# Last head of the memory attention in another order, query panels split ahead, GpSimd's low parts in two pieces

### Which function is being tuned?

```python
def memory_attention(h, mem_n, w_q, w_kv, w_o, q_norm, k_norm):   # h = rms_norm(x, norm_mem_q)
    q = rms_norm((h @ w_q).reshape(b, s, MEM_HEADS, MEM_HEAD_DIM), q_norm)      # 4 heads of 256
    kv = (mem_n @ w_kv).reshape(b, m, 2, MEM_HEADS, MEM_HEAD_DIM)               # 256 memory rows
    k = rms_norm(kv[:, :, 0], k_norm)
    v = kv[:, :, 1]
    sc = jnp.einsum('bqhd,bkhd->bhqk', q, k) * (MEM_HEAD_DIM ** -0.5)
    p = jax.nn.softmax(sc, axis=-1)
    o = jnp.einsum('bhqk,bkhd->bqhd', p, v).reshape(b, s, D_MODEL)
    return o @ w_o                                                              # added to x
```

### What was edited?

- The high parts of query panels 0, 1 and 2 (numbers 36, 37 and 38 of the ring's count) are made by ScalarE at the end of the mixer stage; the low part of panel 0 is made there too. Panel 2 goes to a buffer of its own (`third`). Before, GpSimd made both parts of panels 0 and 1, and panel 2 went to `parts[0]`.
- Loads of the memory stage wait for the low part of the slot's last panel (`splits`) in place of its product.
- In the last head, panel 10 joins 8 and 9 ahead of the last two input tiles, with the banks 0, 1 and 4; panels 10 and 11 have buffers of their own (`cross_parts`). The high copies of input tiles 0 to 3 are made in head 2, of 4 and 5 between the copies of head 3; VectorE's low copies of tiles 0 to 2 come before its work of head 3, and TensorE's order in the last head is another.
- GpSimd writes many low parts in two instructions of half the panel each (`pieces=2`): mixer panels from 8 on, memory panels 1 to 8, all 16 of NSA, and ML's from 6 on.

```diff
@@ -280,6 +280,9 @@
...
         cross_high, cross_low = hid_r[:, 8:16, :], hid_r[:, 0:8, :]
+        cross_parts = {10: bigr[:, 0:4, :].rearrange("p (c a) (b n) -> p c (a b) n", c=2, n=P),
+                       11: hid_r[:, 16:20, :].rearrange("p (c a) (b n) -> p c (a b) n", c=2, n=P)}
+        cross_bank = [0, 1, 4, 1, 0, 1, 0, 1]
         memt = memh_r[:, :, :].rearrange("p (a b) m -> p a (b m)", b=2)
@@ -424,7 +427,7 @@
...
                     for p in range(16):
-                        sp.wait_ge(products, n.at("products", p + 1 - RING))
+                        sp.wait_ge(splits, n.at("splits", p + 1 - RING))
                         src = w8[panel[8] + (6 * (p // 2) + 2 + p % 2 if p < 8 else 16 + p)]
@@ -531,7 +534,7 @@
...
 
-            def split(nth, j, product=None, kt=KD, load=1, halves=False, pair=None):
+            def split(nth, j, product=None, kt=KD, load=1, halves=False, pieces=1, pair=None):
 
@@ -547,6 +550,12 @@
...
                     w, high, low = w[:, 4:kt, :], high[:, 4:kt, :], low[:, 4:kt, :]
+                step = kt // pieces
+                for at in range(0, kt - step, step):
+                    some = slice(at, at + step)
+                    pool.tensor_tensor(low[:, some, :], w[:, some, :], high[:, some, :].bitcast(F32), ALU.subtract)
+                if pieces > 1:
+                    w, high, low = (t[:, kt - step:kt, :] for t in (w, high, low))
                 pool.tensor_tensor(low, w, high.bitcast(F32), ALU.subtract).then_inc(splits, 1)
@@ -613,7 +622,7 @@
...
             for p in range(30):
-                split(p, p % RING, "act" if 10 <= p < 28 else p - 2 if p < 2 else p - 1, load=1 + p // RING)
+                split(p, p % RING, "act" if 10 <= p < 28 else p - 2 if p < 2 else p - 1, load=1 + p // RING, pieces=2 if p >= 8 else 1)
             for a, k in enumerate(LATE[3:]):
@@ -624,20 +633,25 @@
...
                 add_square(p - 30, p % 2)
+            split(36, 36 % RING, "act")
             add_square(6, 0)
...
             n.past(QUERY_RAW)
-            for p in range(10):
-                split(p, p % RING, "act" if p >= 2 else p - 1, load=1 + p // RING)
+            for p in range(1, 9):
+                split(p, p % RING, "act", pair=third if p == 2 else None, pieces=2)
             for a in range(3):
...
                                    ALU.subtract).then_inc(plows, 1)
+            for p in range(9, 12):
+                split(p, p % RING, "act", pair=cross_parts.get(p))
             clear_sum(0)
             pool.wait_ge(cleared, n.at("cleared", 1))
-            for p in range(10, 16):
-                split(p, p % RING, "act")
-                add_square(p - 10, p % 2)
+            for k in range(6):
+                if k not in (2, 3):
+                    p = k + 12 if k < 2 else k + 10
+                    split(p, p % RING, "act")
+                add_square(k, k % 2)
             ffn_split(0, n.at("highs", MEMA["highs"]))
@@ -653,10 +667,10 @@
...
             for p in range(16):
-                split(p, p % RING, p - 1, load=1 + p // RING)
+                split(p, p % RING, p - 1, load=1 + p // RING, pieces=2)
             n.past(NSA)
             for p in range(16):
-                split(p, p % RING, "act" if p >= 6 else p - 1, load=1 + p // RING)
+                split(p, p % RING, "act" if p >= 6 else p - 1, load=1 + p // RING, pieces=2 if p >= 6 else 1)
             n.past(ML)
@@ -1238,6 +1252,10 @@
...
                 out, (high, low) = bank[p % 2 if p else 7][:, :], (parts[p % 2][:, c, :, :] for c in range(2))
+                if p == 11:
+                    high, low = (cross_parts[p][:, c, :, :] for c in range(2))
+                if p == 2:
+                    high, low = (third[:, c, :, :] for c in range(2))
                 if a == 0:
@@ -1303,10 +1321,10 @@
...
 
-                out, (high, low) = bank[p % 2][:, :], (parts[p % 2][:, c, :, :] for c in range(2))
+                out, (high, low) = bank[cross_bank[p - 8]][:, :], (cross_parts.get(p, parts[p % 2])[:, c, :, :] for c in range(2))
                 if a == 0 and not low_parts:
                     pe.wait_ge(splits, n.at("splits", p + 1))
-                    emptied(p % 2, p // 2)
+                    emptied(cross_bank[p - 8], HEADS)
                 for k in range(a, b):
@@ -1359,24 +1377,25 @@
...
             h = HEADS - 1
+            finished(8, 0, 4)
             query_sums(h)
-            finished(8, 0, 3)
+            finished(8, 4, 6)
             spread(h)
-            finished(8, 3, 6)
+            finished(8, 0, 6, True)
             memory_scores(h, 0)
-            finished(9, 0, 2)
             memory_scores(h, 1)
-            finished(9, 2, 5)
+            finished(9, 0, 6)
             turn_pair(h, 0)
-            finished(9, 5, 6)
-            finished(8, 0, 6, True)
+            finished(9, 0, 6, True)
             turn_pair(h, 1)
-            finished(9, 0, 6, True)
+            finished(10, 0, 4)
             memory_out(h, 0)
             memory_out(h, 1)
-            last_pair(8)
-            last_pair(9)
-            for p in range(10, 16):
+            finished(10, 4, 6)
+            finished(10, 0, 6, True)
+            for p in range(8, 11):
+                last_pair(p)
+            for p in range(11, 16):
                 query(p, 0, 24)
@@ -2299,29 +2318,30 @@
...
             root_table()
+            high_part(36, 36 % RING, 35, load=1 + 36 // RING)
             x_square(KD - 2)
             raw_tile(KD - 2, G_MEMQ)
+            high_part(37, 37 % RING, 36, load=1 + 37 // RING)
             act.wait_ge(xs, n.at("xs", KD))
...
             x_square(KD - 1)
+            act.wait_ge(loaded[38 % RING], 16 * n.at(f"loads{38 % RING}", 1 + 38 // RING))
+            act.activation(third[:, 0, :, :], slot[38 % RING][:, :, :], ACT.Copy).then_inc(highs, 1)
             n.past(MIX)
...
 
-            def query_tiles(h):
-
-                for c in range(2):
-                    p = 2 * h + c
-                    act.wait_ge(products, n.at("products", p + 1))
-                    if c == 0 and h >= 1:
-                        act.wait_ge(stats, n.at("stats", h))
-                    made_in = bank[c if p else 7][:, :]
-                    made = act.activation(sqh[:, c, :], made_in, ACT.Square)
-                    if c == 1:
-                        made.then_inc(sqs, 1)
-                    copy((qs, ks)[h % 2][:, c, :], made_in, c, gqk[:, c:c + 1])
-                    dense_high(p + 2, 2)
-                head_root(h)
+            def query_tile(h, c):
+
+                p = 2 * h + c
+                act.wait_ge(products, n.at("products", p + 1))
+                if c == 0 and h >= 1:
+                    act.wait_ge(stats, n.at("stats", h))
+                made_in = bank[c if p else 7][:, :]
+                made = act.activation(sqh[:, c, :], made_in, ACT.Square)
+                if c == 1:
+                    made.then_inc(sqs, 1)
+                copy((qs, ks)[h % 2][:, c, :], made_in, c, gqk[:, c:c + 1])
 
@@ -2338,30 +2358,56 @@
...
 
+            def place_out(h, c):
+
+                act.wait_ge(outs, n.at("outs", 2 * h + c + 1))
+                copy(hid[:, 2 * h + c, :], bank[(7, 2)[c]][:, :], (7, 2)[c])
+
+            def cross_tile(k):
+
+                b = (7, 2)[k % 2]
+                act.wait_ge(free[b], n.at(f"free{b}", k // 2 + 1))
+                high_tile(k, cross_high)
+
             for h in range(HEADS):
-                query_tiles(h)
-                if h == HEADS - 1:
-                    for k in range(3):
-                        high_tile(k, cross_high)
+                last = h == HEADS - 1
+                root_table()
+                query_tile(h, 0)
                 if h >= 1:
-                    for c in range(2):
-                        act.wait_ge(outs, n.at("outs", 2 * h - 1 + c))
-                        copy(hid[:, 2 * h - 2 + c, :], bank[(7, 2)[c]][:, :], (7, 2)[c])
-                if h == HEADS - 1:
-                    for k in range(3, 6):
-                        b = (7, 2)[k % 2]
-                        act.wait_ge(free[b], n.at(f"free{b}", k // 2 + 1))
-                        high_tile(k, cross_high)
+                    dense_high(2 * h + 2, 3)
+                if last:
+                    place_out(h - 1, 0)
+                    place_out(h - 1, 1)
+                query_tile(h, 1)
+                if last:
+                    cross_tile(4)
+                    cross_tile(5)
+                dense_high(2 * h + 3, 3)
+                head_root(h)
+                if 1 <= h < HEADS - 1:
+                    place_out(h - 1, 0)
+                    place_out(h - 1, 1)
+                if last:
+                    for p in (10, 11):
+                        act.wait_ge(loaded[p % RING], 16 * n.at(f"loads{p % RING}", 1 + p // RING))
+                        act.activation(cross_parts[p][:, 0, :, :], slot[p % RING][:, :, :], ACT.Copy).then_inc(highs, 1)
                 memory_exponentials(h, 0)
```

(17 more changed lines are left out.)

### What did one profiled run look like?

The page is one execution under the profiler, slowest core; times in us unless marked ns, Lnnn a source line. Parts: engine busy times, 40 slices in busy tenths (PEclk is TensorE's granted clock), DMA queues, the critical chain, the costliest instruction groups (busy, mean ns, idle before and its releaser), DMA issues.

```text
span 2420.6 us, 28377 instructions
## 1 busy us (share of the span) xinstructions
PE 2339.9 (97%) x10720; PEld 1838.6 (76%) x10720; DVE 899.1 (37%) x1464; ACT 870.8 (36%) x1548; POOL 1024.1 (42%) x506
## 2 busy tenths in 40 slices
PE   7999999999999899999999999999999998999998
PEld 6888887877777688888867655577778877888886
DVE  5443324034522235443231566735431122333411
ACT  4222335155534432223322355635432234222233
POOL 3444458722351444444533422042344443444445
PEclk9999999999999999999999999999999998999999
DMA  4333334322121223333341111021123231233232
GB/s 173 95 95 95 94 97 149 113 70 74 48 87 44 71 95 95 96 93 93 100 139 44 57 40 32 14 61 61 48 87 95 91 96 60 96 96 96 86 96 96
DMA packets 76444, 204.12 MB, mean 84 GB/s; under 512 B 7232, under 2 KB 26176, under 8 KB 75968
## 3 DMA queue, kind: packets, MB, share of 16 engines
q1 hardware_dynamic: 72832, 191.92, 25.7%
q10 hardware_dynamic: 3520, 10.97, 1.3%
HBM read 199.71 MB, written 2.10 MB: 83 GB/s over the span
## 4 chain that ended last, share of the span: by engine, by line
PE 88%; DVE 5%; ACT 3%; POOL 2%; issue 1%; ACTq 0%; DMA 0%; DVEq 0%; POOLq 0%
PE bank L725 15%; PE bank L732 15%; PE bank L726 15%; PE bank L1027 4%; PE bank L1256 3%; PE bank L1870 3%; PE bank L1871 3%; PE bank L1875 3%; PE bank L1537 3%; PE bank L1673 2%; PE bank L1599 2%; PE bank L1626 2%; PE bank L1608 1%; POOL parts L550 1%; PE bank L1553 1%
## 5 line engine op out<-in xcount | busy, mean ns | idle before, releaser
L550 POOL TENSOR_TENSOR parts<-slot,parts 128x1024 fp32r<-128x1024 f32 (+3 forms) x321 | 701.5, 2186 | 872.3 <-ACT parts L1953 868.9
L725 PE MATMUL bank<-hhi,parts 128*128 128x512 f32 x1440 | 561.6, 390 | 5.6 <-POOL parts L550 2.9
L726 PE MATMUL bank<-hhi,parts 128*128 128x512 f32 x1440 | 560.4, 389 | 0.0
L1953 ACT ACTIVATE parts<-slot 128x1024 fp32r<-128x1024 f32 (+2 forms) x282 | 273.0, 969 | 784.0 <-PE bank L732 734.1
L732 PE MATMUL bank<-hlo,parts 128*128 128x512 f32 x1440 | 357.3, 389 | 0.1
L725 PEld LDWEIGHTS bank<-hhi,parts 128*128 128x128 f32 x1440 | 270.3, 188 | 67.1 <-issue 6.4
L732 PEld LDWEIGHTS bank<-hlo,parts 128*128 128x128 f32 x1440 | 270.3, 188 | 56.8 <-DVE hlo L2792 0.8
L726 PEld LDWEIGHTS bank<-hhi,parts 128*128 128x128 f32 x1440 | 270.4, 188 | 55.4
L544 POOL TENSOR_TENSOR parts<-slot,lanes 128x1024 fp32r<-128x1024 f32 x44 | 87.6, 1991 | 310.2 <-PE bank L1537 150.8
L2744 DVE TENSOR_TENSOR silu<-silu,rinv 128x512 f32<-128x512 f32 x66 | 152.0, 2302 | 60.4 <-ACT silu L1996 60.4
L2742 DVE TENSOR_TENSOR ex<-bank,rinv 128x512 f32<-128x512 f32 x66 | 45.5, 690 | 234.1 <-PE bank L732 229.0
(11 more groups left out here) (526 smaller groups left out, 3841.7 us busy)
## 6 DMA issues: line engine op xcount, KB each, us to landing
slot<-w SPq DMA_DIRECT2D x264, 512.0 KB, 3.5
slot<-w SPq DMA_DIRECT2D x88, 256.0 KB, 2.7
slot<-w SPq DMA_DIRECT2D x48, 448.0 KB, 3.2
hid<-w SPq DMA_DIRECT2D x8, 512.0 KB, 3.5
x<-xT ACTq DMA_DIRECT2D x4, 512.0 KB, 9.8
hid<-headtab ACTq DMA_DIRECT2D x8, 256.0 KB, 3.7
big<-cmpw ACTq DMA_DIRECT2D x1, 2048.0 KB, 8.2
hid<-w SPq DMA_DIRECT2D x8, 256.0 KB, 2.6
```

The source lines that it names most:

```text
L550: pool.tensor_tensor(low, w, high.bitcast(F32), ALU.subtract).then_inc(splits, 1)
L725: pe.matmul(out, high[:, k, :], mhi[:, k, :], start=(start and k == 0), stop=False)
L726: pe.matmul(out, low[:, k, :], mhi[:, k, :], start=False, stop=False)
L1953: act.activation(parts[nth % 2][:, 0, 0:kt, :], slot[j][:, 0:kt, :], ACT.Copy).then_inc(highs, 1)
```

### What were the times without the change?

| | |
|---|---|
| time, median of 3 | 2424.87 us (2422.16 to 2425.39) |
| profiled execution | 2422.4 us, span 2420.6 us |
| TensorE matmul (PE) | 2339.9 us busy, 97% |
| TensorE weight load (PEld) | 1838.6 us, 76% |
| GpSimd (POOL) | 1024.1 us, 42% |
| VectorE (DVE) | 899.1 us, 37% |
| ScalarE (ACT) | 870.8 us, 36% |
| granted TensorE clock, mean | 0.984 of full speed |

### What happened to the run time?

Change in run time: -0.92%.

The changed kernel takes 2402.44 us (median of 4, 2401.29 to 2403.53), where the kernel before takes 2424.99 us beside it: ratio 0.9908, 95% interval [0.9896, 0.992]. That is 22.5 us less. The forecast was 2411 us with 2403 to 2419 as its range.

What follows compares the result with a forecast made beforehand. TensorE was taken to bound the memory-attention stage; 10 us of waits, 4 us of clock and 1 us from halved low parts sum to 15 us, less 1 us for new waits: 2411 us, range 2403 to 2419.

Steps and rivals of the forecast that it cites:

- That the waits lie on the path and go: Memory-attention stage: TensorE's waits add up to 11.2 us, and the change removes 10 us of them.
- 1 us for new ones: Taken off the gain for waits that the new order makes.
- The clock term: Memory-attention stage: low clock in three stretches costs 6.7 us at most; 4 us counted as given back.
- The premise that the low clock comes behind idle time: Memory-attention stage: low clock came behind TensorE's idle time; 4 us returns, since another pause may call it up elsewhere.
- Two instructions for a low part: VectorE operations overlapping GpSimd's low parts seem held until these end; halves shrink the stall: 1 us gained, with doubt.
- The other side: Late input tiles, last-head waits for GpSimd, low clock elsewhere, extra instructions delaying panels: 2426 us; chance of slower 0.04.
- Two of the ways to a slower time: ScalarE's two added high parts delay the last input tiles; the last head waits for GpSimd's three low tiles before panel 9.
- The other two: The low clock returns at another place; the extra instructions delay panels elsewhere.

### Why was the prediction right in its direction and too small in size?

**Main cause.** TensorE bounds the memory-attention stage, and the change took away the pauses that stood in it. The stage shrank from 153.4 to 136.3 us, and 1.8 us more went just ahead of it. Of the 17.1 us, 6.9 us are idle time and gaps; the larger part, 10.2 us, is TensorE running the same matmuls at 2.4 GHz where it had been granted 1.2 GHz, for 17.0 us at or behind pauses and for 3.4 us behind none. With query panel 2 alone put back into the shared buffer, one wait of 2.96 us returned, the granted clock was 0.74 in the 20 us around it, and the stage was 7.4 us longer. That is one pair of profiles. By the mean clocks of all executions at most 5 to 8 us of the whole gain are clock, and the other 13 to 14 us are time at full clock, most of it these waits and, in NSA, VectorE's shorter stalls.

**That the waits lie on the path and go.** Right in kind. The forecast took 10 of 11.2 us of TensorE's waits as removed, in and just ahead of the stage. The last head's 1.7, 0.7, 0.7 and 2.3 us and the 2.8 us for panel 2 did go, but four waits of 0.85 to 1.04 us for GpSimd's low parts remained or came anew, 3.9 us in all. The kernel before has 11.7 us of waits with the two smallest counted, so the net was 7.8 us, where the forecast had 10 less 1 us for new ones. Query panel 1 and output panel 8, which the forecast had as split beforehand, are still waited for by 0.85 and 1.03 us. Part of these waits is the halves: with whole low parts they were 3.0 us and the stage was 1.0 us shorter. The larger part of those at panels 4 and 6, the first of the third and fourth head, is a step that the forecast did not price. The change has ScalarE load its table for the square root (`root_table()`, 1.28 us) ahead of the head's copies, and with it the high part of the next panel, on which GpSimd's low part waits, comes later. ScalarE ahead of panel 4, changed kernel:

```profile
730.79 1.28 ACT L1943 ACT_TABLE_LOAD   x1
...
733.24 1.05 ACT L1972 ACTIVATE parts<-slot 128x1024 fp32r<-128x1024 f32 x1
```

and with the last head, ScalarE's order in it included, as before:

```profile
733.88 1.07 ACT L1962 ACTIVATE parts<-slot 128x1024 fp32r<-128x1024 f32 x1
...
740.25 1.28 ACT L2202 ACT_TABLE_LOAD   x1
```

Counted from the start of the last value products ahead of panel 4, the high part begins after 1.87 us in the first (731.37 us) and after 0.34 us in the second (733.54 us), where the table is loaded after it. With this order panels 4 and 6 had no wait at all, though their low parts were in halves.

**The clock term. This is the step that failed.** The forecast priced the low clock at 6.7 us at most, from three stretches (0.89, 0.86 and 0.95), and gave back 4, on the ground that another pause might call it up elsewhere. Two things were wrong. It left out two stretches at half clock of the same stage, at 771.6 and at 822.8 us, 1.7 us each, so that the stage had 10.2 us to give; and it halved what it had counted. In the profile of the changed kernel the clock was 1.00 in the whole stage, 10.2 us back in place of 4. The premise that the low clock comes behind idle time held for 8.5 of the 10.2 us: the stretch at 771.6 us had no pause ahead of it. The doubt was not baseless, as a second profile of the same changed kernel lost 3.4 us to the clock in the stage again, and the next stage lost 1.7 us more to it than before. Even so 6.8 us of the stage's clock loss stayed away in the worse of the two profiles. With 10.2 us for the term, the forecast would have been 2405 us.

**Two instructions for a low part.** The forecast gave this 1 us, with doubt, because few of the long VectorE operations are waited for. This term too was too small: NSA's attention part went from 244.8 to 241.6 us, and with whole low parts in the changed kernel it was 244.9 us. Less the 1.0 us that the halves cost in the memory stage, 2 to 3 us remain. Enough of these operations are waited for. TensorE's waits in that part for VectorE's scaling of the probabilities, kernel before and then changed kernel (total us, times, longest):

```profile
PE bank L1608 <- DVE ex L3185: 4.5, 5, 1.8
PE bank L1608 <- DVE o_sb L3185: 3.5, 3, 1.6
```

```profile
PE bank L1627 <- DVE ex L3231: 3.3, 4, 1.8
...
PE bank L1627 <- DVE o_sb L3231: 0.5, 2, 0.3
```

They fell from 8.0 to 3.8 us, and were 7.7 us with whole low parts in the changed kernel. The mechanism was as supposed. These are VectorE and GpSimd in the mixer, kernel before (start us, us, instruction):

```profile
640.21 2.39 DVE L2914 TENSOR_SCALAR ex<-ex,lanes 128x384 f32<-128x384 f32 x1
642.63 0.62 DVE L2918 SCALAR_TENSOR_TENSOR o_sb<-ex,lanes 128x384 f32<-128x384 f32 x1
...
640.03 2.35 POOL L550 TENSOR_TENSOR parts<-slot,parts 128x1024 fp32r<-128x1024 f32 x1
```

and the changed kernel:

```profile
640.23 1.31 DVE L2960 TENSOR_SCALAR ex<-ex,lanes 128x384 f32<-128x384 f32 x1
641.57 1.50 DVE L2964 SCALAR_TENSOR_TENSOR o_sb<-ex,lanes 128x384 f32<-128x384 f32 x1
...
640.05 1.28 POOL L556 TENSOR_TENSOR parts<-slot,parts 128x512 fp32r<-128x512 f32 x1
641.28 1.38 POOL L559 TENSOR_TENSOR parts<-slot,parts 128x512 fp32r<-128x512 f32 x1
```

VectorE's operation started 0.2 us behind GpSimd's and ended 0.2 us behind it. With the halves it ends at 641.54 us, behind the first one (641.33 us); but the next VectorE operation then waits for the second half. Of 1.08 us won on the first, 0.88 us are lost on the second in this place, so what is left depends on the chain that follows. The Trainium skill, "SBUF — State Buffer", section "SBUF: two separate sides", says that GpSimd and some kinds of VectorE operations take one port pair by an exclusive lock, which the one that starts first holds for its whole instruction. The ends of these rows agree with it.

**The other side.** Two of the ways to a slower time that the forecast named did not come: ScalarE's two more high parts did not delay the stage (from the start of the mixer's last product to that of the first query product are 0.2 us, before 2.0 us), and no wait for GpSimd's three low tiles of the last head is on the trace. The wait of 1.0 us at panel 8 is the only one left there. The other two came in small: the extra instructions delay the panels that TensorE waits for by 0.9 us in all, and the low clock did return at other places, in one of two profiles.

**How the parts add up.** With the start of the stage as before, the changed kernel took 2415.68 us (ratio 0.9957 to the kernel before), with the last head as before 2410.6 us (0.9938), with whole low parts 2408.41 us (0.9933). These three ran on one chip; all of the change took 2405.29 us (0.9917) on another, a time that lies inside the forecast's range, where the first measurement of 2402.44 us lies 0.6 us below it. The start is the largest part, about 10 us by these ratios; last head and halves are about 5 and 4 us, with intervals nearly as wide as these two differences, so that their sizes rest on the stage lengths in the traces (6.8 us, and 3.3 less 1.0 us). What calls up the share of low clock that came and went between two executions of the same kernel stays open.

### What carries over to other kernels?

Where a matmul engine is nearly always busy (97% here), sum every stretch of a stage in which the granted clock is below full before pricing the removal of a wait: a wait of 3 us ahead of the second head's queries cost 3 us of idle time and 5 us of half clock behind it. Take the clock from several executions, as one profile can show all or none of it. Split the first panels behind a stage boundary during the stage before, and give a panel a buffer of its own where the shared one is still in use. Cut long GpSimd operations in two where VectorE's short chain is waited for, and leave them whole where TensorE waits for their end. Keep a table load out of the way of a copy that other engines wait for.

### What did the runs show of the hardware that was not expected?

The granted clock is not a fixed answer to the waits. The same wait of 2.7 us near 640 us had full clock around it in one profile of the changed kernel (1.00 from 640 to 660 us) and 0.91 in the other. In the two profiles the memory stage's clock was 1.00 and 0.98 with the same waits of about 1 us. Nor is a wait needed: in the kernel before and in the kernel before with the new start, 3.4 us at half clock followed 40.6 and 34.7 us in which TensorE was busy throughout. These two stretches, and the two in the second profile of the changed kernel, all began 0.5 to 0.7 us behind the 16 column sums of a head, matmuls with one column; elsewhere the same sums had full clock behind them, so that what decides stays open. The wait of 2.8 to 3.0 us for panel 2, in contrast, had 6.8 to 10.2 us at half clock behind it in each of the three kernels that have it (before, panel 2 put back, start put back), one profile each. And the same small products show the level directly: 16 column sums took 3.41 us behind that wait, and 1.84 to 1.95 us in the changed kernel.
